# Hybrid attention and state-space block: lag weights, lag products and the start reordered

## The diff under test

ScalarE instead of VectorE scales x's third tile; VectorE rounds the first block's high part and GpSimd makes all of its low part in four pieces, for which TensorE waits one at a time. B's rows are transposed behind u1 instead of ahead of it. The first two lag-weight transposes stand in the middle of q2, the other two behind q2, then q3, then the lag products; banks and ScalarE's order go along, and the loads that shift the lags are issued behind the block kc.

```diff
@@ bank_plan
-    use("KR", 6)
     use("WT2", 3)
     use("WT3", 4)
-    use("q3", 0, 2)
-    for m, b in enumerate((1, 3, 4, 2)):
+    use("q3", 6, 2)
+    use("KR", 0)
+    for m, b in enumerate((1, 3, 4, 0)):
         use(f"S{m}", b, 1 + m % 2)
-    use("ksl", 6)
-    for m, b in enumerate((1, 3, 4, 2)):
+    use("ksl", 2)
+    for m, b in enumerate((1, 3, 4, 6)):
         use(f"S{4 + m}", b, 1 + m % 2)
@@ loads
-                    if k == NRAW:
-                        sp.wait_ge(first_low, 1)
...
-                if name == "kwi":
+                if name == "kc":
                     shifted_lags()
@@ GpSimd, first block
-                    nc.gpsimd.tensor_tensor(lo, whole, hi.bitcast(F32), ALU.subtract).then_inc(lo_done, 1)
+                    for k0 in range(0, KT, 2):
+                        ks = slice(k0, k0 + 2)
+                        ins = nc.gpsimd.tensor_tensor(lo[:, ks], whole[:, ks], hi[:, ks].bitcast(F32), ALU.subtract)
+                        ins.then_inc(lo_done if k0 == KT - 2 else first_low, 1)
@@ ScalarE
-            split_hi(0)
+            ac.wait_ge(inv_done, 2)
+            nc.scalar.activation(x_sb[:, 2, :], x_sb[:, 2, :], ACT.Copy, scale=rms[:, 3, 2:3]).then_inc(x2_scaled, 1)
...
-            query(1)
-            query(2)
+            copy_out("q1", q_swap[:, 1, :], -0.125)
             for m in (0, 1):
                 lag_weights(m)
-            evacuate("KR", KR[:, :, :].rearrange("p a b -> p (a b)"), bk("KR")[:, 0:GP * SC])
+            evacuate("q1", qn[:, 1, :], bk("q1")[:, :], scale=-0.125)
             for m in (2, 3):
                 lag_weights(m)
-            query(3)
+            query(2)
+            copy_out("q3", q_swap[:, 3, :], -0.125)
+            evacuate("KR", KR[:, :, :].rearrange("p a b -> p (a b)"), bk("KR")[:, 0:GP * SC])
+            evacuate("q3", qn[:, 3, :], bk("q3")[:, :], scale=-0.125)
@@ TensorE, channel_major with wait_hT
+                        if kt == KT - 2:
+                            pe.wait_ge(lo_done, 1)
+                        elif kt % 2 == 0:
+                            pe.wait_ge(first_low, kt // 2 + 1)
@@ TensorE, order
-            for i in range(NT):
-                pe.wait_ge(xs_done, i + 1)
+            for i, (scaled, count) in enumerate(((xs_done, 1), (xs_done, 2), (x2_scaled, 1), (xs_done, 3))):
+                pe.wait_ge(scaled, count)
...
+            channel_major("u1", "u1")
             pe.wait_ge(b_in, 16 * 2 * B_SHIFTS)
             open_bank(pe, "B")
...
-            channel_major("u1", "u1")
             channel_major("u2", "u2")
...
-            channel_major("q2", "q2")
+            channel_major("q2", "q2", kts=(0, 4))
             pe.wait_ge(w_built, 8)
             pe.wait_ge(w_first, 4)
             for m in (0, 1):
                 lag_weights(m)
+            channel_major("q2", "q2", kts=(4, KT))
+            for m in (2, 3):
+                lag_weights(m)
+            channel_major("q3", "q3")
             wait_drained(pe, "CT0")
             wait_drained(pe, "CT1")
             open_bank(pe, "KR")
...
-            for m in (2, 3):
-                lag_weights(m)
-            channel_major("q3", "q3")
@@ VectorE
-                for i in range(i0, i1):
+                for i in () if i0 == 2 else range(i0, i1):
                     V.tensor_scalar(x_sb[:, i, :], x_sb[:, i, :], rms[:, 3, i:i + 1], None, MUL).then_inc(xs_done, 1)
...
-            V.tensor_tensor(split_views("u0")[1][:, 0:KT // 2], whole[:, 0:KT // 2], split_views("u0")[0][:, 0:KT // 2].bitcast(F32), SUB)\
-                .then_inc(first_low, 1)
+            ve.wait_ge(raw_full[0], raw_count["u0"])
+            V.tensor_copy(split_views("u0")[0], view(raw, 0, wdims("u0"))).then_inc(first_high, 1)
...
             rotate_q(1)
-            build_e(False, 0)
             rotate_q(2)
             rotate_q(3)
+            build_e(False, 0)
```

More of the change, by code:

```diff
@@ L373, in build_program @@
         hi_done, lo_done, part_used = (sem(n) for n in ("w_hi_done", "w_lo_done", "w_part_used"))
-        first_low = sem("first_low_half")
+        first_high, first_low, x2_scaled = (sem(n) for n in ("first_w_high", "first_w_low", "x2_scaled"))
         ssq_done, half_var_done, sqrt_done, xs_done, hhi_done = (sem(n) for n in (
@@ L712, in _ @@
                 if j == 0:
-                    pl.wait_ge(first_low, 1)
-                pl.wait_ge(hi_done, j + 1)
+                    pl.wait_ge(first_high, 1)
+                else:
+                    pl.wait_ge(hi_done, j)
                 if name == "glu0":
@@ L727, in _ @@
                 if j == 0:
-                    hi, lo, whole = (v[:, KT // 2:KT] for v in (hi, lo, whole))
-                if j == 0:
-                    nc.gpsimd.tensor_tensor(lo, whole, hi.bitcast(F32), ALU.subtract).then_inc(lo_done, 1)
+                    for k0 in range(0, KT, 2):
+                        ks = slice(k0, k0 + 2)
+                        ins = nc.gpsimd.tensor_tensor(lo[:, ks], whole[:, ks], hi[:, ks].bitcast(F32), ALU.subtract)
+                        ins.then_inc(lo_done if k0 == KT - 2 else first_low, 1)
                 else:
@@ L1099, in channel_major @@
             def channel_major(job, name, wait_hT=False, kts=(0, KT)):
-                w = weights(name)
+                w = split_views(name) if wait_hT else weights(name)
                 if kts[0] == 0:
@@ L1139, in _ @@
                         fill(ins, f"xT{kt}")
-            pe.wait_ge(first_low, 1)
             channel_major("u0", "u0", wait_hT=True)
@@ L1528, in _ @@
                 inverse_root(sqrt_done, k + 1, i0, i1, inv_done, k + 1)
-                for i in range(i0, i1):
+                for i in () if i0 == 2 else range(i0, i1):
                     V.tensor_scalar(x_sb[:, i, :], x_sb[:, i, :], rms[:, 3, i:i + 1], None, MUL).then_inc(xs_done, 1)
-            ve.wait_ge(hi_done, 1)
-            whole = view(raw, 0, wdims("u0"))
-            V.tensor_tensor(split_views("u0")[1][:, 0:KT // 2], whole[:, 0:KT // 2], split_views("u0")[0][:, 0:KT // 2].bitcast(F32), SUB)\
-                .then_inc(first_low, 1)
+            ve.wait_ge(raw_full[0], raw_count["u0"])
+            V.tensor_copy(split_views("u0")[0], view(raw, 0, wdims("u0"))).then_inc(first_high, 1)
             wait_drained(ve, "G")
```

## What the kernel has to compute

```python
h = rmsnorm(x, norm_g[l])
proj = h @ w_in[l]
(q, kc, vc, ksl, vsl, kwi, vwi, gl, gate_nsa, u, gate_s5, mg) = jnp.split(proj, _split_points(), axis=-1)
qr = rope(q, pos)            # ksl and kwi are rotated in the same way
...
# state-space mixer, 32 groups of 16 channels, 64 complex states each
bu_re = jnp.einsum('btgc,gpc->btgp', ug, bb_re)
bu_im = jnp.einsum('btgc,gpc->btgp', ug, bb_im)
_, _, xr, xi = lax.associative_scan(combine, (ar, ai, bu_re, bu_im), axis=1)
y = jnp.einsum('btgp,gcp->btgc', xr, c_re) - jnp.einsum('btgp,gcp->btgc', xi, c_im)
...
x = x + merged @ w_out[l]
return rmsnorm(x, final_g)
```

## The kernel as it stood

| | before |
|---|---|
| median of 3 runs | 435.0 us (434.41 to 435.28) |
| span of the profiled execution | 432.9 us |
| TensorE matmul busy | 414.0 us, 96% |
| VectorE, ScalarE, GpSimd busy | 61%, 47%, 47% |
| chain that ended last, by engine | PE 56%, DVE 29%, ACT 4% |

### One profiled run, no edit

The page is one execution under the profiler, slowest core; times in us unless marked ns, Lnnn a source line. Parts: engine busy times, 40 slices in busy tenths (PEclk is TensorE's granted clock), DMA queues, the critical chain, the costliest instruction groups (busy, mean ns, idle before and its releaser), DMA issues.

```text
span 432.9 us, 7479 instructions
## 1 busy us (share of the span) xinstructions
PE 414.0 (96%) x2768; PEld 341.1 (79%) x2768; DVE 265.9 (61%) x633; ACT 204.4 (47%) x402; POOL 202.6 (47%) x261
## 2 busy tenths in 40 slices
PE   5899979999999998899999999999999999999994
PEld 5788868889778886677787878788878878878994
DVE  2769996899989999998998811331331331231444
ACT  6744585941444568877756522222222222231533
POOL 0464352255359721327142265665565564575630
PEclk9999989999999999999999999999999999999998
DMA  8996957433752345100110117543333333332105
GB/s 286 146 255 171 162 163 209 140 77 97 205 136 50 83 85 178 48 2 2 50 51 2 48 50 247 190 98 97 98 97 97 98 98 98 97 98 98 48 2 194
DMA packets 71747, 48.19 MB, mean 111 GB/s; under 512 B 20368, under 2 KB 67104, under 8 KB 71712
## 3 DMA queue, kind: packets, MB, share of 16 engines
q1 hardware_dynamic: 71408, 47.39, 42.1%
q10 hardware_dynamic: 304, 0.33, 0.2%
HBM read 43.20 MB, written 4.19 MB: 109 GB/s over the span
## 4 chain that ended last, share of the span: by engine, by line
PE 56%; DVE 29%; ACT 4%; issue 3%; SPq 3%; DMA 2%; POOL 1%; DVEq 0%; POOLq 0%; ACTq 0%
PE bank L1087 16%; PE bank L1089 15%; PE bank L1088 15%; DVE bank L1499 6%; DVE X L1499 5%; DVE prob L1838 3%; PE bank L1369 3%; PE bank L1390 3%; PE bank L1351 2%; DMA raw<-in_w_in 2%; DVE prob L1861 1%; ACT w_hi L787 1%; DVE s5p L1499 1%; ACT q_swap L852 1%; DVE W L1636 1%
## 5 line engine op out<-in xcount | busy, mean ns | idle before, releaser
L736 POOL TENSOR_TENSOR w_lo<-raw,w_hi 128x256 fp32r<-128x256 f32 (+2 forms) x220 | 164.9, 780 | 144.8 <-ACT w_hi L787 133.7
L1087 PE MATMUL bank<-hT_lo,w_hi 128*128 128x512 f32 x288 | 115.3, 400 | 2.3 <-DVE hT_lo L1539 1.1
L1089 PE MATMUL bank<-hT_hi,w_hi 128*128 128x512 f32 x288 | 112.8, 392 | 0.0
L1088 PE MATMUL bank<-hT_hi,w_lo 128*128 128x512 f32 x288 | 112.7, 391 | 0.0
L787 ACT ACTIVATE w_hi<-raw 128x1024 fp32r<-128x1024 f32 (+2 forms) x56 | 58.4, 1044 | 65.8 <-PE bank L1089 65.0
L1087 PEld LDWEIGHTS bank<-hT_lo,w_hi 128*128 128x128 f32 x288 | 54.4, 189 | 16.4 <-issue 3.4
L1089 PEld LDWEIGHTS bank<-hT_hi,w_hi 128*128 128x128 f32 x288 | 54.4, 189 | 11.7
L1088 PEld LDWEIGHTS bank<-hT_hi,w_lo 128*128 128x128 f32 x288 | 54.5, 189 | 10.5
L997 ACT ACTIVATE prob<-prob,nmax 128x128 f32<-128x128 f32 (+2 forms) x64 | 35.1, 551 | 11.5 <-DVE nmax L1838 11.4
L1046 ACT ACTIVATE tmp<-bank 128x512 f32<-128x512 f32 x16 | 9.6, 597 | 60.0 <-PE bank L1089 57.6
L1910 DVE SCALAR_TENSOR_TENSOR tmp<-tmp,bank 128x512 f32<-128x512 f32 x8 | 5.5, 688 | 49.6 <-ACT tmp L1046 49.6
(11 more groups left out here) (253 smaller groups left out, 750.5 us busy)
## 6 DMA issues: line engine op xcount, KB each, us to landing
raw<-in_w_in SPq DMA_DIRECT2D x28, 512.0 KB, 3.9
raw<-in_w_in SPq DMA_DIRECT2D x16, 256.0 KB, 4.1
raw<-in_w_out SPq DMA_DIRECT2D x8, 512.0 KB, 3.7
x_sb<-in_x SPq DMA_DIRECT2D x4, 512.0 KB, 5.1
raw<-in_w_proj_s SPq DMA_DIRECT2D x4, 512.0 KB, 3.4
raw<-in_w_proj_nsa SPq DMA_DIRECT2D x8, 256.0 KB, 3.9
r_sb<-in_x SPq DMA_DIRECT2D x1, 2048.0 KB, 8.5
out<-r_sb SPq DMA_DIRECT2D x7, 256.0 KB, 2.3
```

Of the source, the lines that this page charges most:

```text
L736: ins = nc.gpsimd.tensor_tensor(lo[:, ks, cs], whole[:, ks, cs], hi[:, ks, cs].bitcast(F32), ALU.subtract)
L1087: nc.tensor.matmul(dst, w[0], x[1], start=first, stop=False, skip_group_check=True)
L1088: nc.tensor.matmul(dst, w[1], x[0], start=False, stop=False, skip_group_check=True)
L1089: return nc.tensor.matmul(dst, w[0], x[0], start=False, stop=last, skip_group_check=True)
```

## Expected

TensorE sets the time, with the chain of waits through it and VectorE. Hole 3.7, less 0.9 for the new wait and 0.3 for the start, gives 2.5 us gained; predicted 432.2 us, between 430.8 and 434.0.

## Timing with the edit

The kernel now needs 0.51% less time.

| | before | after |
|---|---|---|
| median, 4 runs each | 434.74 us (434.41 to 435.28) | 432.63 us (432.21 to 432.85) |
| span of the profiled execution | 432.9 us | 431.0 us |
| TensorE matmul busy | 414.0 us | 412.7 us |
| chain that ended last | PE 56%, DVE 29% | PE 66%, DVE 24% |

The ratio of after to before is 0.9949, with a 95% interval of 0.9937 to 0.9961: about 2.1 us faster, inside the forecast range.

A forecast was written before the change was run, and what follows sets the result against it.

The forecast's parts named there:

- slower rival: Behind the new wait for KR's evacuation the clock falls as before (1.5 us) and the scan is held up: 435.9 us; slower, 0.05.
- The hole was worth 3.7 us: Before the second pair of lag-weight transposes: 2.2 us idle plus 1.5 us of work lost to lower clock, removed by the change.
- q3 in a free bank: At the lag weights: q3 takes a free bank, named as part of removing the hole; no size of its own.
- A smaller wait for the copy of the lag products: Before the later state products: TensorE idles 0.8 to 1 us because ScalarE evacuates KR only behind q3's swaps and a weight half.
- The start loses 0.3 us: At u1: B's transposes, 1.09 us, no longer fill the wait for GpSimd's low part; 0.3 us lost in sum with ScalarE's scaling.
- The scaling's 0.3 us: At the start: ScalarE's scaling was to take about 0.3 us off.
- VectorE's scan moves too: Behind the lag weights: VectorE's rotations lose the same wait, so the scan behind them moves too; no separate size.
- the 3.3 us that the forecast allowed for: Upper gain of the whole change, up to 3.3 us where VectorE's scan ends the waits.

## Afterwards

### Why the prediction was right, and where one term was not

The forecast was 432.2 us, the measured time 432.63 us. The forecast's own sum, 2.5 us off the 435.0 us of the kernel before, gives 432.5 us; how it came from there to 432.2 us, to its range and to the 435.9 us of its slower rival was not worked out. The main cause of the gain is that TensorE no longer idles 2.19 us in front of the second pair of lag-weight transposes and no longer runs at a lower clock behind this wait: with that half of the change alone the kernel took 431.83 us, against 434.70 us before. Step by step:

- **The hole was worth 3.7 us, 2.2 us idle and 1.5 us of lower clock.** Right in both parts. The half that is clock is shown by itself: with the hole left in place and filled with 16 useless transposes, the granted clock stayed at 1.00 instead of falling to 0.50, and the kernel took 433.44 us against 434.99 us. The whole can only be had as a remainder: from the C transposes to the start of ksl TensorE took 71.53 - 33.26 = 38.27 us before and 69.36 - 34.09 = 35.27 us after, and with the new wait of 0.95 us taken out the hole was worth 3.95 us. The 0.25 us above the forecast were not traced further.
- **q3 in a free bank belongs to it.** The forecast named this in one clause only, and without it nothing of the gain is left: with the new order on the old banks TensorE waited 2.69 us in front of q3 for VectorE's first rotation, the clock fell to 0.50 again, and the kernel took 435.91 us, ratio 1.0021 to before.
- **A smaller wait for the copy of the lag products, 0.8 to 1 us.** Right: 0.95 us. It is on the path. With that copy moved ahead of q3's second pair of swaps on ScalarE the wait vanished and the kernel took 431.98 us, 0.65 us less than the changed one by the medians. It did not lower the clock, which stays at 1.00 behind it, so the way to a slower kernel, 435.9 us, did not open.
- **The start loses 0.3 us.** This is the term that was mis-sized: it cost 0.83 us in the trace. The mechanism was as forecast: B's transposes used to fill the wait for u1's low part, and now come on top behind u1. With them put back ahead of u1 the changed kernel took 431.81 us, 0.8 us less. The size missed in two places. The forecast let ScalarE's scaling of x take 0.3 us off, and in the profiled execution it took almost nothing off: ScalarE's first copy of the transposed x starts at 13.22 us against 13.24 us, its high part of u1, eight copies later, at 17.79 us against 17.81 us, and GpSimd's low part at 18.98 us against 19.00 us, so that u1 started only 0.40 us earlier (21.84 against 22.24 us). And B behind u1 cost more than its 1.09 us: from the start of u1 to the C transposes TensorE took 12.25 us, against 11.02 us before, 1.23 us more.
- **The scaling's 0.3 us are real, but not in every execution.** They are there where the transposes of x turn to their quicker rate early. In the traces of three other kernels with the new scaling (B put back, the lag products' copy moved, the start alone) they did: the small transposes behind u0 start 15.28 to 15.29 us after TensorE's first matmul, against 15.58 us before and 15.54 us in the changed kernel's trace. Quick transposes with the old scaling (the hole filled, the lag-weight half alone) gained nothing, 15.59 and 15.60 us. Even with the 0.3 us, B behind u1 brought the C transposes 0.66 to 0.68 us late, counted in the same way.
- **The old hole took up a part of a delay from the start, which the forecast left unsaid.** With the start alone on the kernel before, the C transposes were 0.64 us late and the second pair of lag-weight transposes 0.22 us, because ScalarE's list ended the wait there; behind a further wait of 0.32 us ksl was 0.48 us late. The median showed no difference (ratio 0.9994, 0.9979 to 1.0010), but it mixes seven executions like the profiled one with three that took 433.26 to 433.90 us at a higher mean clock.
- **VectorE's scan moves too.** Right: it starts 2.16 us earlier, as TensorE does at ksl (2.17 us), so the scan neither held the gain back nor added to it, and the 3.3 us that the forecast allowed for did not come. The span is 1.9 us shorter; between the first and the third part of the compression 2.17 us of lead becomes 1.95 us, with a new wait of 0.15 us for a load of its weights among TensorE's waits.

In the trace the sum at ksl is 3.95 - 0.95 - 0.83 = 2.17 us, forecast as 2.5 us. The start cost 0.5 us more than forecast, and the hole gave 0.25 us more; that these two misses cancel in part is luck.

### What to carry to other kernels

A wait of the bounding engine is worth more than its length when the clock falls behind it; read the granted clock of the microseconds after it, too. Before you move work away from a wait, look up what released the next job's buffer: a second wait may end almost at the same time, and then order and buffers have to change together. A filler that closes a wait is free only where it stands, and a later wait may take up a part of an earlier delay until that wait is removed. And look at the single times beside a median: with the start alone, three of ten executions took 433.26 to 433.90 us and seven 434.49 to 435.87 us, and the median hid both groups.

### What the runs showed of the hardware

The granted clock reads 1.00 in every window of the first 14 us, and still the transposes run at two rates there. TensorE's windows of the kernel after, start of the span (length, busy time and count, granted clock, DMA):

```profile
10.00:11.00 1.00, 1.00 (x7) 1.00 1.19 290
11.00:12.00 1.00, 1.00 (x12) 1.00 0.84 160
```

Seven transposes to the microsecond become twelve at about 11 us. In the run with B's transposes put back the quicker rate comes earlier, with nine already here:

```profile
8.00:9.00 1.00, 1.00 (x9) 1.00 1.17 341
```

In the profiled execution after, TensorE has no wait for x at all, so its own slow transposes, not the scaling, set when x was turned; the run with B's transposes put back waited 0.53 us for ScalarE's scaled tile. What decides when the quicker rate begins was not tried.
